# Encoder layer with 32 experts: weighted expert rows added to x1 in memory, router on the rows before their norm

### What is the reference?

```
x = x + mix @ w_out                                  # x1, 768 rows
h = rmsnorm(x, norm_moe)
g = softmax(h @ w_rg + b_rg)                         # 4 groups, the best one is taken
e = softmax(the 8 expert logits of that group)       # the best 2, renormalised
gate[row, expert] = g_top * e_top                    # 2 of 32 experts for each row
for e in range(32):
    a = silu(h @ w_eg[e]) * (h @ w_eu[e])            # 1024 -> 256
    out = out + gate[:, e:e+1] * (a @ w_ed[e])       # 256 -> 1024
x = x + out
y = rmsnorm(x, norm_final)
```

### Which lines change?

- The router's transposes read x1, not h2. The router's weights are multiplied by the norm's gain once, and its logits by the row's 1/rms when they leave PSUM. h2 is still made, for the gathers. The order of the last steps of the projection, transposes, router and routing changes with it.
- The table holds one index per slot instead of two (64 columns become 32), and its first six matmuls come before the last router step. The ranks are compared directly, and the modulo of the rank moves behind the start of the experts. The first two index columns are written by VectorE, so the first two gathers need no GpSimd copy.
- Expert 1's weights no longer wait for the stores of h2. x1 is stored to a new tensor, sum_d, tile by tile.
- 64 transposes of a constant (FILL) are put on TensorE ahead of the first expert.
- A second, float32 table gives each slot its weight. ScalarE scales the expert's result by it, and the scatter adds the row to sum_d in memory. Both choices of a row go to the same place, so each scatter waits for the one before to have landed.
- The tail loads six tiles of sum_d instead of twelve of y_d, and only the norm is left to do.

```diff
+    normed = lambda i: one("norm2", i) + one("h2", i)
...
+    steps += r2[4:5] + h2T(3) + r3[4:5] + one("norm2", 4) + one("router", 3) + one("rank", 0)
+    steps += r2[5:6] + h2T(4) + r3[5:6] + one("h2", 4) + normed(5) + h2T(5) + one("router", 4)
+    steps += [S(kind="table_begin")] + one("router", 5) + one("route", 1) + one("rank", 1) + [S(kind="table")]
...
+                if s.kind == "h2T" and s.half == 0:
+
+                    evac_done(sp, E_, find(kind="ts", dest=("out", 3), i=s.i)[0].job)
+                    sp.dma_start(sum_d[s.i * P:(s.i + 1) * P, :], x1[:, s.i, :]).then_inc(x1_out, 16)
...
             load(kinds, 0, 0, 0)
-            sp.wait_ge(h2_out, 16 * NT)
             load(kinds, 1, 1, 1)
...
-            sp.wait_ge(over_mm, 1)
...
+                if isinstance(e, int) and e == 0:
+                    sp.wait_ge(w_mm, 1)
...
-                for j in range(2):
-                    sp.dma_start(y_pair[:, i, j, :], y_d[j * T + i * P:j * T + (i + 1) * P, :]).then_inc(pair_in[i], 16)
+                sp.dma_start(x_sum[:, i, :], sum_d[i * P:(i + 1) * P, :]).then_inc(sum_in[i], 16)
...
+            def scatter(e, p, ring):
+
+                if isinstance(e, int) and e == 0:
+                    pool.wait_ge(w_evac, 1)
+                    pool.wait_ge(x1_out, 16 * NT)
+                if not (isinstance(e, int) and e < ring):
+                    pool.wait_ge(y_out, e * 16 + (1 - ring) * 16)
+                    pool.sem_inc(y_free, 1)
+                pool.tensor_copy(y_idx[:, p:p + 1], slot_x[:, bass.ds(e, 1)]).then_inc(y_copied, 1)
+                pool.tensor_copy(y_w[:, p:p + 1], slot_w[:, bass.ds(e, 1)]).then_inc(y_copied, 1)
+                pool.wait_ge(y_copied, e * 2 + 2)
                 pool.wait_ge(y_done, e + 1)
+
+                if not (isinstance(e, int) and e == 0):
+                    pool.wait_ge(y_out, e * 16)
                 pool.sem_inc(y_ready, 1)
...
+                pool.indirect_dma_start(sum_d, bass.IndirectOffsetOnAxis(ap=y_idx[:, p:p + 1].bitcast(U32), axis=0),
+                                        m_y[:, p, :], None, bounds_check=T - 1, oob_is_err=False,
+                                        compute_op=ALU.add).then_inc(y_out, 16)
...
             pool.wait_ge(h2_out, 16 * NT)
-            for e in range(4):
+            pool.wait_ge(x_first, 1)
+            for e in range(2):
+                pool.sem_inc(x_ready, 1)
+                gather(e)
+            evac_done(pool, E_, find(kind="table")[0].job)
+            for e in range(2, 4):
...
+            def result(e, p, ring):
                 act.wait_ge(y_mm, e + 1)
...
+                act.wait_ge(y_copied, e * 2 + 2)
+                if not (isinstance(e, int) and e < ring):
+                    act.wait_ge(y_out, e * 16 + (1 - ring) * 16)
                 for half in range(2):
...
+                    ins = act.activation(m_y[:, p, half * 512:(half + 1) * 512], psum[B_Y[half]][:, :], ACT.Copy,
+                                         scale=y_w[:, p:p + 1])
...
+            for _ in range(FILL):
+                pe.transpose(psum[B_AT[1]][:, 0:P], ident[:, :], ident[:, :])
             xt(0, 0, 0)
             gate_up("front", 0, 0, 0, 2)
             xt(1, 1, 0)
             gate_up("back", 0, 0, 0, 2)
...
+            pe.wait_ge(w_hot_done, 1)
             for j in range(2 * NT):
...
+                ins = pe.matmul(psum[B_AT[1]][:, 0:LATE], row_hot[:, j, :].bitcast(F32), w_hot[:, j, :],
                                 start=j == 0, stop=j == 2 * NT - 1)
...
             lo_weights("front", 0, 0, 0)
             lo_weights("back", 0, 0, 0)
+            overflow_rows()
             lo_x(0, 0)
-            gates_in()
+            overflow_slots()
             lo_weights("front", 1, 1, 1)
-            overflow()
             lo_x(1, 1)
+            late_table()
             lo_weights("back", 1, 1, 1)
-            overflow_table()
-            gates()
...
-                    for j in range(2):
-                        ins = dve.scalar_tensor_tensor(x1[:, i, :], y_pair[:, i, j, :], pair_w[:, i, j:j + 1], x1[:, i, :],
-                                                       ALU.mult, ALU.add)
...
+            for i in range(NT):
+                dve.wait_ge(std3, i + 1)
+                link(dve.reciprocal(rstd[:, i:i + 1], std[:, i:i + 1]))
+                if i == 0:
+                    dve.wait_ge(gfin_in, 16)
+                dve.scalar_tensor_tensor(y_fin[:, i, :], x_sum[:, i, :], rstd[:, i:i + 1], g_fin[:, :],
+                                         ALU.mult, ALU.mult).then_inc(fin_done, 1)
```

More of the change, by code:

```diff
@@ L48 @@
 OEVEN = OVER + OVER % 2
+LATE = NE + 2 * OEVEN
 NEG = -1e30
@@ L66 @@
 BT = 3
+FILL = 64
 GW = 256
@@ L264, in plan @@
     r2, r3 = proj("out", 2), proj("out", 3)
+    one = lambda kind, i: [S(kind=kind, i=i)]
     h2T = lambda i: [S(kind="h2T", i=i, half=h) for h in range(2)]
[L266 to L278, removed]
+    normed = lambda i: one("norm2", i) + one("h2", i)
+    steps += r2[0:2] + r3[0:1] + normed(0) + r3[1:2] + normed(1)
+    steps += h2T(0) + r2[2:3] + one("router", 0) + h2T(1) + r3[2:3] + normed(2) + one("router", 1)
+    steps += r2[3:4] + h2T(2) + r3[3:4] + normed(3) + one("router", 2) + one("route", 0)
+    steps += r2[4:5] + h2T(3) + r3[4:5] + one("norm2", 4) + one("router", 3) + one("rank", 0)
+    steps += r2[5:6] + h2T(4) + r3[5:6] + one("h2", 4) + normed(5) + h2T(5) + one("router", 4)
+    steps += [S(kind="table_begin")] + one("router", 5) + one("route", 1) + one("rank", 1) + [S(kind="table")]
     jobs = Jobs()
@@ L303, in plan @@
             s.job = [x for x in steps if x.kind == "ts" and x.dest == s.dest and x.i == s.i][0].job
+        elif s.kind == "table_begin":
+            s.job = [x for x in steps if x.kind == "table"][0].job
     n = 0
@@ L439, in build @@
         r_bias = at("r_bias", [P, NR], F32, 205.5)
+        g_rows = at("g_rows", [P, KD], F32, 205.75)
         route_kb = [136.0]
@@ L461, in build @@
         l_exp = route("l_exp", [P, NT, NE])
-        slot_xy = route("slot_xy", [P, 2, SLOTS], I32)
+        slot_x = route("slot_x", [P, SLOTS], I32)
+        slot_w = route("slot_w", [P, SLOTS])
         pair_w = route("pair_w", [P, NT, 2])
@@ L466, in build @@
         y_idx = route("y_idx", [P, 2], I32)
+        y_w = route("y_w", [P, 2])
         assert route_kb[0] <= 140
@@ L488, in build @@
         o_base = route("o_base", [P, NT, 2])
-        val = route("val", [P, 2 * NT, 2])
-        tab0 = route("tab0", [P, 2, NE])
+        val = route("val", [P, NT, 2])
+        tab0 = route("tab0", [P, NE])
+        w_kept = route("w_kept", [P, NT, 2])
+        w_over = route("w_over", [P, NT, 2])
         over_f = route("over_f", [1, OVER + 1])
         assert route_kb[0] <= 203.8125, route_kb
-        slot_hot = at("slot_hot", [P, 2 * NT, 2, NE], F32R, 116)
+        slot_hot = at("slot_hot", [P, 2 * NT, NE], F32R, 116)
         row_hot = at("row_hot", [P, 2 * NT, P], F32R, 120)
-        over_hot = at("over_hot", [P, 2 * NT, 2, OEVEN], F32R, 126)
         slot_is = at("slot_is", [P, 2 * NT, OEVEN], F32, 127.25)
+        w_hot = at("w_hot", [P, 2 * NT, LATE], F32, 164)
         kinds = ("gate", "up", "down")
@@ L574, in build @@
         y_mm, y_done = sem("y_mm"), sem("y_done")
-        y_out = [sem("y_out0"), sem("y_out1")]
+        y_out = sem("y_out")
+        x1_out, w_hot_done, w_mm, w_evac = sem("x1_out"), sem("w_hot_done"), sem("w_mm"), sem("w_evac")
+        y_free = sem("y_free")
         results_in, y_copied = sem("results_in"), sem("y_copied")
-        x_ready, y_ready = sem("x_ready"), sem("y_ready")
+        x_ready, y_ready, x_first = sem("x_ready"), sem("y_ready"), sem("x_first")
+        wr_done = sem("wr_done")
         gfin_in = sem("gfin_in")
-        pair_in = [sem(f"pair_in{i}") for i in range(NT)]
-        sum_done, sq3, std3, fin_done = sem("sum_done"), sem("sq3"), sem("std3"), sem("fin_done")
+        sum_in = [sem(f"sum_in{i}") for i in range(NT)]
+        sq3, std3, fin_done = sem("sq3"), sem("std3"), sem("fin_done")
         out_done = sem("out_done")
@@ L955, in _ @@
                     pool.dma_start(h2_d[s.i * P:(s.i + 1) * P, :], h2[:, s.i, :]).then_inc(h2_out, 16)
-            evac_done(pool, E_, find(kind="table")[0].job)
             def take_idx(e, p, ring):
[L962 to L965, removed]
+                pool.wait_ge(xt_mm, e + (1 - ring))
+                pool.tensor_copy(x_idx[:, p:p + 1], slot_x[:, bass.ds(e, 1)]).then_inc(x_copied, 1)
+                pool.wait_ge(x_copied, e - 1)
                 pool.sem_inc(x_ready, 1)
@@ L993, in tile @@
                     gather(p)
-                scatter(e, p, k)
+                scatter(e, p, 2)
             first_tiles(pool.Fori, tile)
-            pool.wait_ge(over_evac, 1)
             def beyond_tile(e, j, k, u):
@@ L1001, in beyond_tile @@
                 gather(0)
-                scatter(e, 0, k)
+                scatter(e, 0, 1)
```

(144 more changed lines are left out.)

50 lines of the change are left out of this document (15 added, 35 removed).

### What does the profiler show before the change?

One profiled execution on the slowest core, in us unless ns is written; L12 is line 12 of the kernel. 1 busy time (PEld: TensorE's weight loads), 2 busy tenths in 40 slices (PEclk: granted clock), 3 DMA queues, 4 the chain that ended last, 5 costly groups with the idle time before them and its releaser, 6 DMA issues.

```text
span 1292.1 us, 18457 instructions
## 1 busy us (share of the span) xinstructions
PE 1181.9 (91%) x7238; PEld 1066.5 (83%) x7238; DVE 641.7 (50%) x1059; ACT 602.5 (47%) x998; POOL 335.1 (26%) x227
## 2 busy tenths in 40 slices
PE   8999999998899999999999999998399999999960
PEld 6999898898878878799999999998378887777750
DVE  4201512436653443455302112435498998888857
ACT  5333635545644445133212213122377888787843
POOL 0231111123203111131112023110234655544510
PEclk9999899899999999999999999999599999999995
DMA  6541101124102021112121211503679999999817
GB/s 219 172 131 34 33 13 46 46 77 119 50 1 68 1 65 33 34 46 66 41 66 51 76 54 65 185 33 118 232 292 369 369 378 352 350 369 358 345 60 293
DMA packets 92534, 184.51 MB, mean 143 GB/s; under 512 B 16345, under 2 KB 67949, under 8 KB 84270
## 3 DMA queue, kind: packets, MB, share of 16 engines
q1 hardware_dynamic: 81566, 167.42, 36.6%
q0 software_dynamic: 10896, 16.08, 3.5%
HBM read 179.72 MB, written 28.65 MB: 161 GB/s over the span
## 4 chain that ended last, share of the span: by engine, by line
PE 68%; DVE 10%; ACT 9%; DMA 7%; issue 5%; POOL 1%; SPq 0%; POOLq 0%; ACTq 0%; DVEq 0%
PE bank L1294 11%; PE bank L1296 11%; PE bank L1295 11%; DMA raw_gu<-in_w_exp_up 5%; PE bank L1361 5%; PE bank L1362 4%; PE bank L1363 4%; PE bank L1495 2%; PE bank L1494 2%; PE bank L1493 2%; PE bank L1442 2%; PE bank L1373 2%; ACT w_hi L1038 1%; PE bank L1395 1%; PE bank L1417 1%
## 5 line engine op out<-in xcount | busy, mean ns | idle before, releaser
L912 POOL TENSOR_TENSOR w_lo<-raw,w_hi 128x2048 fp32r<-128x2048 f32 (+2 forms) x34 | 140.7, 4139 | 599.1 <-ACT w_hi L1038 453.9
L1294 PE MATMUL bank<-hT_hi,w_hi 128*128 128x384 f32 (+1 forms) x592 | 203.2, 343 | 2.5 <-POOL w_lo L912 1.8
L1295 PE MATMUL bank<-hT_lo,w_hi 128*128 128x384 f32 (+1 forms) x592 | 200.0, 338 | 0.0
L1296 PE MATMUL bank<-hT_hi,w_lo 128*128 128x384 f32 (+1 forms) x592 | 199.9, 338 | 0.0
L1906 DVE TENSOR_TENSOR lo_gu<-raw_gu,hi_gu 128x2048 fp32r<-128x2048 f32 x64 | 146.2, 2285 | 4.9 <-ACT hi_gu L1027 4.8
L1027 ACT ACTIVATE hi_gu<-raw_gu 128x2048 fp32r<-128x2048 f32 x64 | 122.4, 1918 | 55.8 <-issue 49.4
L1361 PE MATMUL bank<-w_hi,hT_hi 128*128 128x256 f32 x432 | 124.8, 289 | 0.0
L1362 PE MATMUL bank<-w_lo,hT_hi 128*128 128x256 f32 x432 | 122.1, 283 | 0.0
L1363 PE MATMUL bank<-w_hi,hT_lo 128*128 128x256 f32 x432 | 122.1, 283 | 0.0
L1294 PEld LDWEIGHTS bank<-hT_hi,w_hi 128*128 128x128 f32 (+1 forms) x592 | 112.4, 190 | 6.4 <-issue 5.2
L1295 PEld LDWEIGHTS bank<-hT_lo,w_hi 128*128 128x128 f32 (+1 forms) x592 | 112.3, 190 | 0.3
(11 more groups left out here) (297 smaller groups left out, 2559.7 us busy)
## 6 DMA issues: line engine op xcount, KB each, us to landing
raw_gu<-in_w_exp_gate SPq DMA_DIRECT2D x32, 1024.0 KB, 10.7
raw_gu<-in_w_exp_up SPq DMA_DIRECT2D x32, 1024.0 KB, 13.2
raw_down<-in_w_exp_down SPq DMA_DIRECT2D x32, 1024.0 KB, 14.7
raw<-in_w_in SPq DMA_DIRECT2D x25, 1024.0 KB, 5.6
y_pair<-y_d SPq DMA_DIRECT2D x12, 512.0 KB, 8.7
raw<-in_w_in SPq DMA_DIRECT2D x8, 512.0 KB, 5.5
raw<-in_w_proj_b SPq DMA_DIRECT2D x4, 1024.0 KB, 4.9
raw<-in_w_out SPq DMA_DIRECT2D x4, 1024.0 KB, 5.4
```

The source lines that it names most:

```text
L912: pool.tensor_tensor(w_lo[:, g % 2, 0:kb, 0:n], raw[:, g % 2, 0:kb, 0:n], w_hi[:, g % 2, 0:kb, 0:n].bitcast(F32), ALU.subtract).then_inc(w ...
L1294: pe.matmul(out, l_hi, r_hi, start=j == 0, stop=False)
L1295: pe.matmul(out, l_hi, r_lo, start=False, stop=False)
L1296: ins = pe.matmul(out, l_lo, r_hi, start=False, stop=j == n - 1)
```

### How fast was the old version?

| what | value |
|---|---|
| median of 3 runs | 1293.77 us |
| profiled execution, its own time | 1294.23 us |
| its span in the trace | 1292.1 us |
| TensorE busy | 1181.9 us (91%) |
| VectorE busy | 641.7 us (50%) |
| ScalarE busy | 602.5 us (47%) |
| GpSimd busy | 335.1 us (26%) |
| 890 to 922 us: PE busy, clock, DMA share | 18.95 us of 32, 0.69, 0.62 |
| 922 to 955 us: PE busy, clock, DMA share | 21.03 us of 33, 0.73, 0.61 |
| 955 to 1000 us: PE busy, clock, DMA share | 44.66 us of 45, 1.00, 0.96 |
| 1050 to 1150 us: PE busy, clock, DMA share | 96.34 us of 100, 1.00, 0.94 |
| 1253 to 1292 us: PE busy, VectorE busy, DMA share | 0 us of 39, 23.30 us, 0.64 |
| indirect scatters to y_d, issue to landing | 2.6 / 8.3 / 12.9 us (least, median, most) |

### What was predicted before the run?

Between the two ends, TensorE and the 16 DMA engines were taken as both nearly full, at some 9.3 us per expert. The sum was 1293.8 - 9 - 13 + 6 = 1278 us, between 1264 and 1300.

### Did it help?

Run time went up by 1.6%.

The change makes the kernel slower: 1313.35 us against 1294.04 us, the medians of 4 runs each on the same chip, ratio 1.0156 (95% interval 1.0125 to 1.0186). One of the four runs after the change took 1678.76 us at a clock of 0.647 and is left out of the ratio; the others lie between 1309.94 and 1314.81 us. The profiled execution took 1314.81 us, its span is 1312.9 us.

A forecast was written before the change was run, and what follows sets the result against it.

The forecast's parts named there:

- a gain of 9 us ahead of the experts: Last output projection to first expert: 3.2 us from the dropped GpSimd copy, 6 to 7 us from the rest, 9 us in all.
- 13 us in the tail: Tail: one VectorE pass per tile instead of three, 1.5 us on ScalarE, half the bytes, saving about 13 us.
- grow by some 6 us: Expert stage: scatters also read their destination, on DMA engines 94 to 96% busy, so the stage grows some 6 us.
- The doubling: Expert stage: about half of the gathers' and scatters' 10.2% is scatter; doubling that half asks 5% more of the DMA engines.
- The forecast of the other side: Expert stage: if adds lengthen 8.3 us landings over 2 us, scatters set the pace, about 1310 us; slower by over 1%: 0.19.

### Why was the prediction wrong?

The prediction was 1278 us, and the kernel took 1313.35 us. It added a gain of 9 us ahead of the experts and 13 us in the tail, and gave 6 us back for the adding scatters.

**The main cause.** The change loses by its adding scatters. They load the DMA engines more (the indirect transfers' share of the engines' time goes from 10.1% to 13.9% in two kernels that differ in the add alone), in a stage whose pace the DMA engines help to set. Without the add this stage took 9.59 us for an expert, with it 10.69. With the adds replaced by plain writes, and everything else of the change kept, waits included, the kernel took 1271.5 us, ratio 0.9864 to the kernel before; with the adds it took 1313.35 us, ratio 1.0156. Adding scatters alone, put into the kernel before, made 1324.37 us out of 1291.59. And it is their extra traffic that costs: with scatters that take turns between two tensors, so that none has to wait for the one before, the kernel took 1267.8 us with plain writes, 1307.24 us with adds, and 1303.99 us with plain writes and one more indirect transfer of as many rows from memory. The last two are the same within the intervals of their ratios.

**Which step failed.** The gains were sized well: without adds and without the wait between scatters the change saves 1290.93 - 1267.8 = 23.1 us, where 22 was expected. In the traces the first scatter comes 10.7 us earlier and the part behind the last scatter is 14.5 us shorter. The failed step is the term for the added traffic, "grow by some 6 us". It measures 39.4 us between the two kernels without the wait (1307.24 - 1267.8), over six times as much. Not all of that need be the add's: in the traces 31 x 1.10 = 34 us of it lie between the first scatter and the last, and 4.6 us ahead of the first scatter, where nothing adds yet. This part comes from the start of the program, which one profiled execution got through some 5 us later than the other (the same step of GpSimd, which writes w_lo, starts at 131.77 us in the one with adds and at 126.98 in the other); whether the medians hold it too, no run tells. So the term is 34 to 39 us.

The doubling behind it was right. Indirect transfers took 10.1% of the engines' time at 9.59 us per expert, 0.97 us, and 13.9% at 10.69 us with adds, 1.49 us. That is 0.52 us more per expert, about what was assumed (5% of 9.3 us). The prediction does not say how this became 6 us. At full price it is 0.52 x 32 = 17 us, so 6 us means that most of it was expected to fit into the 4 to 6% of DMA share that was left. It did not, and even the full price is only half of what was measured. The share did not rise: it was 0.92 without adds and 0.90 with them, while the distance between scatters grew by 1.10 us, about twice the added engine time. The kernel before shows the same two to one: with adding scatters alone, 10.5% at 9.54 us became 14.7% at 10.67 us, 0.57 us more engine time and 1.13 us more distance. A load starts only when a buffer of its ring of three is free, which would leave the engines gaps that extra bytes do not fill. That is an argument and was not tested; no run had a fourth buffer.

The trace of the kernel before had shown that the weight loads pace this stage. Its chain that ended last, 1000 to 1220 us, by share of the stretch:

```profile
by line: DMA raw_gu<-in_w_exp_up 28.0%; issue 10.3%; PE bank L1495 10.0%; PE bank L1494 10.0%; PE bank L1493 9.9%; PE bank L1294 5.8%; PE bank L1295 5.0%; PE bank L1296 5.0%; PE bank L1480 4.8%; ACT hi_gu L1027 3.3%; ACT hi_down L1027 3.3%;
```

The load of the up weights alone is 28% of the chain, so this stage was already paced by the loads in turns with TensorE. ScalarE's long waits (over 0.6 us) ahead of the conversion of gate and up weights ended, in all 22 cases of the kernel before, 0.07 us after a load of up weights had landed, 38 us in sum. Where adds are made but no scatter waits for the one before, the same load lands after 16.7 us instead of 13.7, these waits come to 54.5 us instead of 37.0 with plain writes, and TensorE's granted clock goes from 1.00 to 0.97, TensorE being busy for 197.43 us of the 220 instead of 211.14. How the second half of the 1.10 us divides between later landings and the lower clock was not separated.

The Trainium skill, "DMA: Bandwidth & Descriptors", section "Rules for kernel authors", says that an accumulating DMA reads its destination and writes it later, with nothing that protects the bytes in between. The traces agree on the read, as the indirect queue's time for each MB goes from 2.8 to 4.2 us with the adds. By that rule a scatter has to wait until the one before has landed, as the change makes it; no run here shows a lost sum. The Trainium skill, "Collectives: The Full Stack", section "The bandwidth ceiling: the fold count and why AG ≠ RS ≠ AR", says of the adds in a reduce-scatter between cores that they are slow for their second source read and not for the add's own cycles. The runs agree for one core: 1303.99 us with a second transfer and no add, 1307.24 us with the add.

**The forecast of the other side** was right in its time, about 1310 us, and that was in good part luck. It said: if an add makes a landing more than 2 us longer, the scatters, each waiting for the one before, set the pace. This came true as far as it goes: a scatter lands after 10.4 us instead of 8.3, GpSimd waits 70.7 us of 220 for landings, and the changed kernel goes from scatter to scatter in 11.03 us instead of 9.54. But it is not what costs the time. The wait costs only 3.7 us with plain writes (1271.5 against 1267.8, not clear of their intervals), and with adds the ratio is 1.0156 with it and 1.0130 without it. With it taken away, ScalarE waited for the weights instead, and 10.69 of the 11.03 us remained: the added traffic alone holds the stage nearly as long. The forecast had one limit where there are two, close together, and removing the wait only uncovers the other. The copies of index and weight, for which ScalarE waited 49.1 us, were no main cause either: made one expert ahead, they left the kernel at 1307.37 us, ratio 1.0118.

### What carries over to other kernels?

Before moving a sum into a scatter, count the second read as full traffic in the stage where the scatters run. If that stage's loads appear on the chain that ended last, take each microsecond of added engine time as at least one microsecond of stage, even at a DMA share of 0.92 to 0.94. Here it cost two. When a new wait shows up large in the changed kernel, remove the wait and the traffic separately before blaming either: here the long waits on landings were only the nearer of two limits, and a plain second transfer of the same size gave the same loss. The two good parts, the shorter path to the first gather and the short tail, are separate from how the sum is made; but the short tail needs one finished sum, which here only the adds provide.

### What did the runs show that was not expected?

- The DMA share went down as the traffic of each expert went up: 0.92 without adds and 0.90 with them, both without the wait between scatters. The counted rate fell from 353 to 325 GB/s.
- A software-issued queue took 2.8 us of the 16 engines' mean time per MB with plain traffic (10.1% of 220 us for 8.02 MB) and 4.2 us per MB with adding scatters (13.9% for 7.34 MB). If the scatters' half of the MB is counted twice, as read and written, the second figure is 2.8 as well, and so it is where the extra read is a counted transfer of its own (14.0% for 11.10 MB). So the profile does not seem to count an add's read. The weights' queue stayed at 2.6 us per MB in both (81.5% for 69.53 MB, 76.4% for 64.05 MB), so the weights' packets were hardly slowed; they came later.
- GpSimd's copy of the factors that scale an expert's result (128 x 1 values) took 0.17 to 0.19 us in 20 of 32 cases in the changed kernel, 0.73 to 0.76 us in 4, and 2.25 to 2.30 us in 8. In the kernel before, 30 of GpSimd's 64 index copies took over 0.4 us, and all 30 ended within 0.05 us of the end of a VectorE instruction.
